# A transformer layer with routed experts: the first expert's rows and biases fetched ahead of the item table, its first weight pieces rounded ahead of it, and the gates computed behind them

**Profile.** The page is one execution under the profiler, slowest core; times in us unless marked ns, Lnnn a source line. Parts: engine busy times, 40 slices in busy tenths (PEclk is TensorE's granted clock), DMA queues, the critical chain, the costliest instruction groups (busy, mean ns, idle before and its releaser), DMA issues.

```text
span 2508.1 us, 39656 instructions
## 1 busy us (share of the span) xinstructions
PE 2352.8 (94%) x10842; PEld 1586.2 (63%) x10843; DVE 1879.4 (75%) x2564; ACT 1470.1 (59%) x1626; POOL 238.7 (10%) x228
## 2 busy tenths in 40 slices
PE   6999999999939999999999999999999999999898
PEld 3454455545526778677777776777675676776443
DVE  4583555535467999889999998899887797998374
ACT  2113343444325787678878876687665675876244
POOL 1200000002220001000000001001010010010130
PEclk9999999999959999999999999999999999999999
DMA  6006900062327999899999999899997797997661
GB/s 195 21 13 231 345 22 22 13 208 74 103 71 260 343 369 357 306 314 370 365 354 371 368 356 322 293 367 356 316 296 255 252 364 263 367 357 248 262 215 53
DMA packets 446234, 629.49 MB, mean 251 GB/s; under 512 B 21097, under 2 KB 380521, under 8 KB 445782
## 3 DMA queue, kind: packets, MB, share of 16 engines
q1 hardware_dynamic: 391074, 532.20, 62.6%
q10 hardware_dynamic: 40304, 55.05, 6.1%
q0 software_dynamic: 14800, 41.51, 5.2%
HBM read 558.55 MB, written 68.57 MB: 250 GB/s over the span
## 4 chain that ended last, share of the span: by engine, by line
PE 77%; issue 7%; DVE 6%; DMA 4%; ACT 3%; DVEq 1%; SPq 1%; ACTq 0%; POOL 0%; POOLq 0%
PE bank L600 14%; PE bank L602 13%; PE bank L601 13%; PE bank L1326 6%; PE bank L763 4%; PE bank L1439 4%; PE bank L1349 3%; PE bank L1316 2%; PE bank L649 2%; PE bank L1369 2%; PE bank L594 2%; PE bank L1398 2%; PE bank L589 2%; PE bank L572 2%; DMA raw<-in_w_down_dram 1%
## 5 line engine op out<-in xcount | busy, mean ns | idle before, releaser
L1719 ACT ACTIVATE whi<-raw 128x2048 fp32r<-128x2048 f32 x456 | 871.5, 1917 | 377.4 <-PE bank L602 295.6
L864 DVE TENSOR_TENSOR wlo<-raw,whi 128x2048 fp32r<-128x2048 f32 x456 | 1035.8, 2283 | 49.7 <-PE bank L602 39.8
L600 PE MATMUL bank<-whi,xhi 128*128 128x512 f32 x1216 | 479.2, 394 | 0.0
L601 PE MATMUL bank<-whi,xlo 128*128 128x512 f32 x1216 | 475.4, 391 | 0.0
L602 PE MATMUL bank<-wlo,xhi 128*128 128x512 f32 x1216 | 475.3, 391 | 0.0
L600 PEld LDWEIGHTS bank<-whi,xhi 128*128 128x128 f32 x1216 | 229.0, 188 | 64.0 <-issue 19.8
L602 PEld LDWEIGHTS bank<-wlo,xhi 128*128 128x128 f32 x1216 | 228.8, 188 | 49.0
L601 PEld LDWEIGHTS bank<-whi,xlo 128*128 128x128 f32 x1216 | 228.9, 188 | 48.1
L600 PE MATMUL bank<-whi,hhi 128*128 128x512 f32 x608 | 243.2, 400 | 0.0
L601 PE MATMUL bank<-whi,hlo 128*128 128x512 f32 x608 | 237.8, 391 | 0.0
L602 PE MATMUL bank<-wlo,hhi 128*128 128x512 f32 x608 | 237.4, 390 | 0.0
(11 more groups left out here) (294 smaller groups left out, 3071.9 us busy)
## 6 DMA issues: line engine op xcount, KB each, us to landing
raw<-in_w_gate_up_dram SPq DMA_DIRECT2D x608, 512.0 KB, 5.5
raw<-in_w_down_dram SPq DMA_DIRECT2D x152, 1024.0 KB, 8.8
expert_rows<-zeros ACTq DMA_DIRECT2D x1, 33280.0 KB, 105.2
expert_rows<-ysb ACTq DMA_DIRECT2D x38, 512.0 KB, 7.1
xall<-in_x_dram SPq DMA_DIRECT2D x8, 512.0 KB, 10.4
uT<-in_w_out_dram SPq DMA_DIRECT2D x1, 4096.0 KB, 13.1
raw<-in_w_ple_gate_dram SPq DMA_DIRECT2D x1, 4096.0 KB, 19.5
h<-h_scratch SPq DMA_DIRECT2D x8, 512.0 KB, 4.9
```

Source lines behind the costliest of these rows:

```text
L600: pe.matmul(dst, stat_hi[:, kt], hi, start=False, stop=False)
L601: pe.matmul(dst, stat_lo[:, kt], hi, start=False, stop=False)
L864: dve.tensor_tensor(wlo[:, c % LO], raw[:, c % RAW], whi[:, c % HI].bitcast(F32), ALU.subtract).then_inc(lo_ready, 1)
L1719: act.activation(whi[:, c % HI], raw[:, c % RAW], ACT.Copy).then_inc(hi_ready, 1)
```

**Starting point.**

| what | value |
|---|---|
| median of three runs | 2520.17 us (2514.21 to 2522.26) |
| the profiled execution's own time | 2509.81 us |
| its span in the profile | 2508.1 us |
| TensorE (PE) busy | 2352.8 us, 94% of the span |
| VectorE (DVE) busy | 1879.4 us, 75% |
| ScalarE (ACT) busy | 1470.1 us, 59% |
| GpSimd (POOL) busy | 238.7 us, 10% |
| chain of waits that ended last, by engine | PE 77%, issue 7%, DVE 6%, DMA 4%, ACT 3% |

**Reference program.**

```python
def moe_ffn(xt, w_router, b_router, w_gate_up, b_gate_up, w_down, b_down):
    logits = (xt @ w_router + b_router).astype(jnp.float32)
    top_val, top_idx = lax.top_k(logits, TOP_K)          # 4 of 32
    gates = jax.nn.softmax(top_val, axis=-1)
    ...
    def expert_rows(args):
        rows, e = args
        gu = rows @ w_gate_up[e] + b_gate_up[e]
        gate = jnp.minimum(gu[:, :D_FF], SWIGLU_LIMIT)
        up = jnp.clip(gu[:, D_FF:], -SWIGLU_LIMIT, SWIGLU_LIMIT)
        hid = (up + 1.0) * (gate * jax.nn.sigmoid(gate * SWIGLU_ALPHA))
        return hid @ w_down[e] + b_down[e]

    yb = lax.map(expert_rows, (xb, blk_e))
    y = jax.ops.segment_sum(yb.reshape(cap, d).astype(jnp.float32) * buf_g[:, None],
                            buf_tok, num_segments=t + 1)[:t]
    return y.astype(xt.dtype)

def reference(...):
    ...
    h = h + rms_norm(mix, g_mix_post[i])
    u = rms_norm(h, g_ffn_pre[i])
    ffn = moe_ffn(u, ...)
    h = h + rms_norm(ffn, g_ffn_post[i])
    ple = (p[i] @ w_ple[i]) * jax.nn.sigmoid(h @ w_ple_gate[i])
    h = h + rms_norm(ple, g_ple_post[i])
    return h
```

**Modification.** GpSimd fetches the first item's token numbers, rows and (always) the rows and biases of a tail of expert 0 before it adds to `stage3_end`, from constant places in the list instead of from the table. If the first item has no tail, that fetch stands as an extra one, so the semaphore counts of the tail's fetches are kept in registers (`fetched` on TensorE and VectorE, `skew` on GpSimd). TensorE transposes the first rows, ScalarE rounds six pieces and VectorE splits four before they wait for the table. The zeroing of `bsp` and the setting of `one_r` go from VectorE to GpSimd. `row_of` and `gate` are computed by VectorE behind the first tail pieces, and tiles are laid out anew so that what is written early overlays nothing still in use. `GROUP` stays 8.

```diff
@@ tiles @@
-        idx_all = later.take(NT * TOPK).rearrange("p (t k) -> p t k", k=TOPK)
-        rank_all = later.take(NT * TOPK).rearrange("p (t k) -> p t k", k=TOPK)
+        idx_all = early.take(NT * TOPK).rearrange("p (t k) -> p t k", k=TOPK)
+        rank_all = early.take(NT * TOPK).rearrange("p (t k) -> p t k", k=TOPK)
...
@@ class Items @@
-            def __init__(self, eng, name, fields):
+            def __init__(self, eng, name, fields, fetches=False):
...
+                if fetches:
+                    self.fetched = eng.alloc_register(f"{name}_fetched")
+                    eng.reg_mov(self.fetched, 2)
+                    with eng.If(self.value(TWO) > 0):
+                        eng.reg_mov(self.fetched, 1)
...
+                            if self.fetches:
+                                self.kf = eng.snap(self.fetched, min_val=1, max_val=MAX_ITEMS + 2)
                             with eng.If(live > 0):
                                 with eng.If(two > 0):
                                     body(n, k1, True)
                                     eng.reg_add(self.twos, self.twos, 1)
+                                    if self.fetches:
+                                        eng.reg_add(self.fetched, self.fetched, 1)
@@ experts_pe @@
-            pe.wait_ge(bias_zero, 2)
-            pe.wait_ge(sel_set, 1)
...
-            items = Items(pe, "pe", (LIVE, TWO))
+            turn_rows(0)
+            pe.transpose(banks(7)[:, 0:P], ident, ident).then_inc(stage3_end, 1)
+            pe.wait_ge(stage3_end, 4)
+            pe.wait_ge(tab_in, 16)
+            pe.wait_ge(bias_zero, 2)
+            pe.wait_ge(sel_set, 1)
+            items = Items(pe, "pe", (LIVE, TWO), True)
...
             with pe.If(items.value(TWO) > 0):
-                turn_tail_rows(0, 0)
-                hold(pe, xt_ready, 1)
-            turn_rows(0)
-            with pe.If(items.value(TWO) > 0):
+                turn_tail_rows(1, 1)
                 for c in range(AHEAD):
                     tail_ahead(0, 0, c)
@@ experts_dve @@
-            dve.memset(one_r[:].bitcast(F32), 1.0).then_inc(bias_zero, 1)
-            dve.memset(bsp[:].bitcast(F32), 0.0).then_inc(bias_zero, 1)
...
+            for s in range(2):
+                dve.wait_ge(u2_out[s], 16 * NT // 2)
+            dve.wait_ge(u2t_done, 2 * NT)
             for c in range(LO):
                 split_lo(0, c)
-            columns(0)
+                if c == 1:
+                    columns(0)
+            dve.wait_ge(stage3_end, 4)
+            dve.wait_ge(tab_in, 16)
+            items = Items(dve, "dve", (LIVE, TWO), True)
             with dve.If(items.value(TWO) > 0):
                 for c in range(AHEAD):
-                    tail_ahead(0, c)
+                    tail_ahead(0, c, 1)
+            finish_gates()
@@ GpSimd @@
+            pool.memset(bias_t[:], 0.0).then_inc(tail_zero, 1)
             pool.wait_ge(ids_out, 16 * TOPK * NT)
+            pool.dma_start(ids[:], list_dram[0:P, :]).then_inc(ids_in, 16)
+            pool.dma_start(ids_t[0:TAIL], list_dram[P:P + TAIL, :]).then_inc(ids_t_in, 16)
+            pool.memset(one_r[:].bitcast(F32), 1.0).then_inc(bias_zero, 1)
+            for s in range(2):
+                pool.wait_ge(u2_out[s], 16 * NT // 2)
+            pool.wait_ge(ids_in, 16)
+            pool.indirect_dma_start(out=xg[:], out_offset=None, in_=u2_dram,
+                                    in_offset=bass.IndirectOffsetOnAxis(ap=ids[:], axis=0)).then_inc(xg_in, 16)
+            pool.wait_ge(ids_t_in, 16)
+            pool.indirect_dma_start(out=xgt[0:TAIL], out_offset=None, in_=u2_dram,
+                                    in_offset=bass.IndirectOffsetOnAxis(ap=ids_t[0:TAIL], axis=0)).then_inc(xgt_in, 16)
+            pool.memset(bsp[:].bitcast(F32), 0.0).then_inc(bias_zero, 1)
+            pool.wait_ge(tail_zero, 1)
+            pool.dma_start(bias_t[0:TAIL], b_gate_up[0, 0].partition_broadcast(TAIL)).then_inc(bias_t_in, 16)
+            for j in range(GROUPS):
+                pool.dma_start(bias_d[j * TAIL:j * TAIL + TAIL],
+                               b_down[0, 0, j * 256:j * 256 + 256].partition_broadcast(TAIL)).then_inc(bias_d_in, 16)
+            pool.wait_ge(xgt_in, 16)
+            pool.wait_ge(bias_t_in, 16)
+            pool.wait_ge(bias_d_in, 64)
             pool.memset(zero_i[:, 0:1], 0).then_inc(stage3_end, 1)
             pool.wait_ge(stage3_end, 4)
             pool.wait_ge(tab_in, 16)
-            for s in range(2):
-                pool.wait_ge(u2_out[s], 16 * NT // 2)
-
-            pool.memset(bias_t[:], 0.0).then_inc(tail_zero, 1)
-            pool.wait_ge(tail_zero, 1)
+            skew = pool.alloc_register("pool_skew")
...
-            prepare(0)
+            pool.reg_mov(skew, 2)
+            with pool.If(read(pool, 0, TWO) > 0):
+                pool.reg_mov(skew, 1)
@@ ScalarE @@
-            act.wait_ge(e3, TABLE_STEP)
-            act.activation(junk3[:, 0:1], junk3[:, 1:2], ACT.Copy).then_inc(stage3_end, 1)
-            act.wait_ge(stage3_end, 4)
-            act.wait_ge(tab_in, 16)
-            act.wait_ge(rows_zero, 16)
...
+            act.wait_ge(out_done, NT)
+            for c in range(HI):
+                split_hi(0, c)
+                if c == 4:
+                    columns(0)
+            act.activation(mark3, ident[:, 0:1], ACT.Copy).then_inc(stage3_end, 1)
+            act.wait_ge(stage3_end, 4)
+            act.wait_ge(tab_in, 16)
+            act.wait_ge(rows_zero, 16)
             items = Items(act, "act", (LIVE, TWO))
-            for c in range(HI):
-                if c == 4:
-                    with act.If(items.value(TWO) > 0):
-                        tail_columns(0)
-                    columns(0)
-                split_hi(0, c)
             with act.If(items.value(TWO) > 0):
+                tail_columns(0)
                 tail_sigmoid(0, 0)
@@ VectorE, end of stage 3 @@
             step(dve.tensor_copy(item_i[:], item[:]))
-            row_t = idx_all[:].rearrange("p t k -> p (t k)").unsqueeze(2).to_broadcast([P, NT * TOPK, E])
...
-            dve.tensor_copy(gsum[:, 0:1], gtmp[:, 0, 0:1]).then_inc(stage3_end, 1)
-            dve.wait_ge(stage3_end, 4)
-            dve.wait_ge(tab_in, 16)
-            experts_dve(dve)
+            dve.memset(hot[:, 0, 0:1], 0.0).then_inc(stage3_end, 1)
+
+            def finish_gates():
+                row_t = idx_all[:].rearrange("p t k -> p (t k)").unsqueeze(2).to_broadcast([P, NT * TOPK, E])
+                step(dve.tensor_tensor(hot_all[:], row_t, iota_e.unsqueeze(1).to_broadcast([P, NT * TOPK, E]), ALU.is_equal))
+                step(dve.tensor_tensor(hot_all[:], hot_all[:], first[:].unsqueeze(1).to_broadcast([P, NT * TOPK, E]),
+                                       ALU.mult))
+                step(dve.tensor_reduce(idx_all[:].rearrange("p t k -> p (t k)"), hot_all[:], mybir.AxisListType.X, ALU.add))
+                step(dve.tensor_tensor(row_of[:], idx_all[:], rank_all[:], ALU.add))
...
+            experts_dve(dve, finish_gates)
```

More of the change, by code:

```diff
@@ L207, in layer @@
         pref = later.take(4 * E).rearrange("p (a b e) -> p a b e", a=2, b=2)
-        idx_all = later.take(NT * TOPK).rearrange("p (t k) -> p t k", k=TOPK)
-        rank_all = later.take(NT * TOPK).rearrange("p (t k) -> p t k", k=TOPK)
+        idx_all = early.take(NT * TOPK).rearrange("p (t k) -> p t k", k=TOPK)
+        rank_all = early.take(NT * TOPK).rearrange("p (t k) -> p t k", k=TOPK)
         item = later.take(8)
         item_i = later.take(8).bitcast(I32)
-        gtmp = later.take(NT * TOPK).rearrange("p (t k) -> p t k", k=TOPK)
-        gsum = later.take(NT)
+        gtmp = early.take(NT * TOPK).rearrange("p (t k) -> p t k", k=TOPK)
+        gsum = early.take(NT)
+        mark3 = early.take(1)
         moe = ExitStack()
@@ L220, in layer @@
         wlo = sb("wlo", [P, LO, 4, 512], F32R)
-        xhi = sb("xhi", [P, KD, P], F32R)
-        xlo = sb("xlo", [P, KD, P], F32R)
         hhi = sb("hhi", [P, KD, P], F32R)
         hlo = sb("hlo", [P, KD, P], F32R)
-        xg = sb("xg", [P, D])
         ysb = sb("ysb", [P, D])
+        sums = sb("sums", [P, 512])
         gat = sb("gat", [P, 256])
@@ L230, in layer @@
         hid = sb("hid", [P, 2, 256])
-        bsp = sb("bsp", [P, 3 * D], F32R)
-        one_r = sb("one_r", [P, P], F32R)
+        ysb_t = sb("ysb_t", [P, 256])
+        mark = sb("mark", [P, 1])
+        xg = sb("xg", [P, D])
+        xgt = sb("xgt", [P, D])
+        bias_t = sb("bias_t", [P, 2 * DFF])
+        bias_d = sb("bias_d", [P, 256])
+        xhi = sb("xhi", [P, KD, P], F32R)
+        xlo = sb("xlo", [P, KD, P], F32R)
         ids = sb("ids", [P, 1], I32)
         ids_t = sb("ids_t", [P, 1], I32)
-        xgt = sb("xgt", [P, D])
+        sel = sb("sel", [P, TAIL])
+        one_r = sb("one_r", [P, P], F32R)
+        bsp = sb("bsp", [P, 3 * D], F32R)
         xt = sb("xt", [P, KD, TAIL])
         htail = sb("htail", [P, KD, TAIL])
[L238 to L241, removed]
```

(68 more changed lines are left out.)

**Effect.** Change in run time: -0.34%.

| | median | lowest to highest | runs |
|---|---|---|---|
| before | 2516.34 us | 2511.27 to 2522.32 | 20 |
| after | 2508.66 us | 2502.78 to 2514.25 | 20 |

The ratio is 0.9966 (95% interval 0.9957 to 0.9975): 8.6 us of 2516, with 6.3 to 10.8 us inside the interval. (The two medians alone differ by 7.7 us.) The profiled run of the changed kernel took 2508.42 us, close to its median. The one of before took 2509.81 us, 6.5 us under its median, so the two spans differ by only 1.5 us and can't be set against each other; the stretches inside them can.

The account below looks back on a forecast made before the run. TensorE, idle at the handover but busy 47.4 of 49 us from about 748, was taken as the bound. A start 10.5 us sooner, less 1.5 and 2, was given as net 7 to 8: 2512 from 2520 us, range 2504 to 2521.

Parts of the forecast that it names:

- The first tail matmul 10.5 us sooner: Handover from routing to experts: TensorE's first tail matmul starts at about 730.5 instead of 741 us, 10.5 us gained.
- GpSimd releases the others, 17.5 us after the last list issue: Handover barrier: GpSimd, after fetching, zeroing and bias issues, not the gates, releases the engines at about 727 us, not 721.
- the way from there to the first tail matmul: Behind the release only registers, the tail's transposes and their copy remain; first tail matmul at about 730.5 us.
- The three terms that the prediction names for this way: From release to first tail matmul: registers 1.5 us, the tail's transposes 1.0, their copy 0.4.
- The gates on VectorE cost 1.5 us: Gates now run on VectorE before its split of piece 4; with idle time there, 1.5 us is charged.
- The added counters cost 2 us: Item loop: the added counter costs TensorE perhaps 0.05 us in each of 38 items, 2 us.
- the strongest way to a slower kernel: Longer item loop costs TensorE 0.4 us per item, 15 us, gates' delay passed on: near 2529; slower by over 0.3%: 0.12.
- The clock ramp follows TensorE's start: Clock granted at 0.68 from 737 to 748 us: the ramp still follows TensorE's start, so no gain is counted.
- The two charges: Amounts given back from the gain: 1.5 us for gates on VectorE, 2 us for added counters on TensorE.

**Why the prediction was right, and which of its terms were not.**

**The main cause.** The kernel became 8.6 us faster (ratio 0.9966, 0.9957 to 0.9975) because TensorE starts the expert stage sooner: from the issue of the last list write to the first tail matmul it took 31.5 us before (31.8 in a second profile) and 21.2 us after, 10.3 us less. Behind that point TensorE is busy nearly all the time, and most of the lead is kept.

**Where the 10.3 us come from.** With the early fetch and the late gates both undone, the start came 27.0 us after the last list issue. So 4.5 us of the gain come from the rest: a fetch without register reads, with both lists of token numbers under way at once, with the zeroing out of its way, and early rounding. These four are not separated further, but 3.2 of the 4.5 us lie ahead of the fetch of the token numbers. With the gates late and the fetch behind the barrier it is 24.7 us (2.4 less), with the fetch early and the gates in front 24.8 us (2.2 less), and with both 21.2 us. So neither is "the" gain: each is worth 2.2 to 2.4 us without the other and 3.5 to 3.6 us with it. These are lengths from one profile each; the stretch repeated to 0.3 us in two profiles of the kernel before. The times agree, but less sharply: 2512.2 us with the fetch put back, 2511.8 us with the gates put back, 2508.7 us with both in place.

**"The first tail matmul 10.5 us sooner": right.** It was 10.3 us. (The 721.34 us given for the start of the fetch before the change is that of the zeroing of bias_t; the token numbers were fetched from 724.69 us.)

**"GpSimd releases the others, 17.5 us after the last list issue": missed, with errors that cancelled.** That the 10.3 us came so near is in part luck. GpSimd's add came after 16.2 us. The last was ScalarE's, after 16.8 us, with the table within 0.1 us of it. So the release came 0.7 us sooner than forecast, and the way from there to the first tail matmul, put at 3.5 us, took 0.9 us longer (4.4 us). Most of that lies ahead of the tail's transposes, where registers are read: 2.8 us passed from the release to them, and 1.5 us were put in. It was 2.8 us too with the zeroing moved to ScalarE, where xlo was done before the release. (The three terms that the prediction names for this way add up to 2.9 us, not 3.5.) Two things were left out of the sum up to the release. First, ScalarE adds only behind `xhi`, the rounded first rows, and the sixth weight piece that it rounds (1.9 us), and these hang on the landing of the rows. Second, VectorE's table was late: a copy and a tensor_scalar that take 0.17 and 0.18 us took 2.40 and 3.36 us while GpSimd zeroed bias_t and bsp, and each ended 0.03 us behind the zeroing. With the zeroing on ScalarE both steps were short again and the table was sent 5.5 us sooner. Nor was the table's way through DRAM as short as before: its first transfer took 2.9 us from issue to landing, and 1.4 us before.

The Trainium skill, "SBUF — State Buffer", section "Who interferes with whom", has a rule for this: copy, cast and tensor_scalar can, where their operands meet its conditions, take the port pair that VectorE shares with GpSimd, and whoever issues first has the pair for the whole instruction while the other fully blocks. The kinds of step that were held agree with it: here a copy and a tensor_scalar, and with the added counters taken out a cast (3.38 us). With fetch and gates both undone, four tensor_tensor splits ran beside the zeroing and took 8.89 us, as against 8.88 us before. Who issued first the traces don't show: each held step is recorded as starting 0.5 to 0.7 us ahead of the zeroing that held it.

**"The gates on VectorE cost 1.5 us": too high.** They ran from 742.9 to 747.5 us, and the first item took 55.6 us on TensorE, against 55.7 and 55.8 us before. Four pieces were split ahead, and VectorE had idle time to catch up: the cost was nothing that can be seen.

**"The added counters cost 2 us": not shown.** The 0.05 us in each of 38 items was a guess that no row stood behind. Without the counters the ratio to before was 0.9962 (0.9948 to 0.9977), against 0.9966, and the loop was not shorter (1589.7 us).

**What the sum put at nothing: the new layout of the tiles.** In all six kernels that have it (the changed one and the five in which parts of it were undone or moved), the products that read `xhi` or `xlo`, the gate and up products of an item, run slower. Twenty-four of them without a pause take 5.83 us, where they took 5.67 us in both profiles of before; the three groups of them have 19.4 us more busy time with the change, and the products with `hhi` hardly any more. TensorE's pauses take up a part of that. The item loop took 1586.0 to 1592.0 us in the six kernels and 1581.2 and 1587.0 us before, which is far from the 15 us that the prediction named as the strongest way to a slower kernel. That the place of these two tiles is the cause was not tested.

**"The clock ramp follows TensorE's start": right here.** The granted clock went from its lower level (1.2 GHz) to the higher (2.4 GHz) 3.0 us after the first tail matmul before the change and 3.6 us after it.

**The total: 2512 us from 2520.** The gain was put at 7 to 8 us and was 8.6 (6.3 to 10.8). The terms as given, 10.5 us less 1.5 and 2, make 7.0 us, so 2513. The time came 3 us lower than the 2512, because the kernel before was set at 2520.17 us, a median of three runs, where twenty gave 2516.34. The two charges, 3.5 us together, had no cost behind them that the runs show, but they stood for losses in other places: about 1 us in the last list writes ahead of the handover, 0.6 us of it beside a clock that fell earlier, and some of the slower products in the item loop. So the mechanism of the gain was right, and the size of what was given back was luck. The 10.3 us lie inside the interval of the measured gain, so the times alone don't call for a loss at all.

**What to carry to other kernels.**

At a handover between stages, list every add to the barrier with the chain behind it. Here GpSimd's loads, the table and ScalarE's last rounding ended within 0.7 us of each other, so making one of them 5.5 us faster moved the start by 1.3 us only. Measure such a stretch from an event inside it (here the last list write): two profiles of one kernel differed by 6.3 us in their spans, while this stretch repeated to 0.3 us.

Where a change lays tiles out anew, compare the mean duration of each large group of products before and after, even of those that the change does not touch. Here 394 ns had become 400, and apart from TensorE's busy time nothing on the page pointed to it.

**What the runs showed of the hardware.**

- A zeroing on GpSimd held single small steps of VectorE: 0.17 us became 2.40, 0.18 became 3.36, and a cast of 0.17 became 3.38. Each ended 0.03 to 0.04 us behind the zeroing. It showed in each of the three kernels that kept these zeroings beside the table's steps, and in none of those that didn't.
- The issue of one and the same indirect DMA (the tail's rows) took GpSimd 0.90 us in some kernels and 1.79 or 2.72 us in others. In the slow cases VectorE was in the long splits of weights (2.28 us each); that they are the cause was not tested, and the issue for the main rows took only 1.17 us beside such splits with the fetch put back.
- How long the lower clock lasts after TensorE's start is no constant: 3.0 to 4.2 us in seven profiles, and 8.7 us in the one with the zeroing on ScalarE, where the first bias matmul came 2.0 us later after the first tail matmul than with the change (9.3 against 7.2 us).
- Products of one shape ran at another pace with another layout of the tiles: those with `xhi` and `xlo` took 394, 391 and 391 ns in the mean before and 400, 396 and 396 ns with the change. Why is not shown.
- A table of 4 KB took 1.4 us from issue to landing in DRAM in the kernel before and where the fetch stood behind it. With the early fetch under way it took 2.8 to 3.7 us in three kernels, but 1.4 us again with the added counters taken out; the cause is open.
